# Key/value projection, query/gate projection and forgetting attention joined into one stage

### What is the reference?

```python
h   = rms_norm(x, norm_g) * (1 + scale) + shift          # kv modulation
k, v, f = split(h @ w_kvf, [1024, 2048])                  # 16 heads of 64; f: 16 columns
F   = cumsum(log_sigmoid(f + b_f), axis=tokens)
h   = rms_norm(x, b_pre_g) * (1 + scale_b) + shift_b      # modulation of the layer
q, z = split(h @ w_in, 2);  q = q * 64 ** -0.5
for each block of 128 queries:                            # causal
    logits = q @ k.T + F[t] - F[s]
    o = softmax(logits) @ v
out = (o * silu(z)) @ w_out
```

### What was edited?

One stage `at` takes the place of `pk`, `pb` and attention. The normalized activations are split once, without modulation; the scale goes into the weights before they are split, and shift times weight is summed on VectorE and turned into a bias by small TensorE products. Eight groups of 512 columns follow in the order k, k, q, q, v, z, z, v. V is computed by token, with the activations as the stationary operand, so it needs no transposes. The gates are one tile of fp32 matmuls. Attention's buffers lie on those of the activations and of spare parts (V of group 7 is computed last). During the last group, pair 0 and the halves of pair 1 that the rough logits read are loaded, and the rough logits of the first three units are made.

```diff
-def plain_projection(nc, name, s_xnT, s_mod, gain, shift_at, scale_at, w, first_scale, s_split, second, s_second, ...
-def attention(nc, s_K, s_Fp, s_V, s_Q, s_ZT, s_u2T):
+def projections_and_attention(nc, s_xnT, s_mod, kv_gain, kv_w, kv_b_f, b_gain, b_w, s_K, s_V, s_F, s_Q, s_ZT, s_u2T):
+    GROUPS = [("k", 0), ("k", 1), ("q", 0), ("q", 1), ("v", 0), ("z", 0), ("z", 1), ("v", 1)]
+    EARLY = 8
+    PER_TILE = ITEM_END[2] // EARLY
+    ROUGHS = {s - EARLY: range(s * PER_TILE, (s + 1) * PER_TILE) for s in range(EARLY)}
...
+        h_high, h_low = (st.sb(n, [P, NB, KC, BLK], F32R) for n in ("h_high", "h_low"))
+        w_high, w_low = (st.sb(n, [P, KC, BLK], F32R) for n in ("w_high", "w_low"))
...
+        K1, K2 = ([halves(h_high[:, 2 * s + a]) for s in range(2)] for a in range(2))
+        Q1, Q2 = ([halves(h_low[:, 2 * s + a]) for s in range(2)] for a in range(2))
...
+        def split_steps(x):
+            kind, g, t, n = x
+            if g == LAST or n != NB - 1 or kind == "f":
+                return []
+            if kind == "v":
+                return [(g + 1, s) for s in range(TPG)] if t == TPG - 1 else []
+            return [(g + 1, s) for s in ([0, 1] if t == 1 else [t] if t > 1 else [])]
...
+                if e == last_event + 1:
+                    w_split.wait(sp, 2 * TPG * (LAST + 1) - 1)
...
+                    for n in range(NB):
+                        load_one(sp, 0, n)
...
+                if e == last_event + 3:
+                    for n in range(NB):
+                        load_two(sp, 0, n)
+                        load_values(sp, 0, n)
+                if e == last_event + 5:
+                    for n in range(NB):
+                        load_one(sp, 1, n)
...
+            def feature_tile(g, t, n):
...
+                for k in range(KC):
...
+                    mm(Y[b % NB], w_high[:, k, at], h_high[:, n, k], start=k == 0, stop=False)
+                    mm(Y[b % NB], w_high[:, k, at], h_low[:, n, k], start=False, stop=False)
+                    ins = mm(Y[b % NB], w_low[:, k, at], h_high[:, n, k], start=False, stop=k == KC - 1)
...
+            def token_tile(g, i):
...
+                    if i == 0 and k % (KC // 2) == 0:
+                        for t in range(TPG):
+                            w_split.wait(pe, 2 * (g * TPG + t) + k // (KC // 2))
+                    mm(Y[b % NB], h_high[:, n, k, at], w_high[:, k], start=k == 0, stop=False)
+                    mm(Y[b % NB], h_high[:, n, k, at], w_low[:, k], start=False, stop=False)
+                    ins = mm(Y[b % NB], h_low[:, n, k, at], w_high[:, k], start=False, stop=k == KC - 1)
...
+            def gate_tile():
...
+                for k in range(KC):
+                    for h in (h_high, h_low):
+                        for n in range(NB):
+                            ins = mm(Y[F_BLOCK % NB][n * SB:(n + 1) * SB], wg_scaled[:, k], h[:, n, k].bitcast(F32),
+                                     start=k == 0 and h is h_high, stop=k == KC - 1 and h is h_low)
...
+            def bias(g):
...
+                if GROUPS[g][0] == "v":
+                    ins = mm(total, ones[:, :], acc[:, :], start=True, stop=True)
+                else:
+                    for t in range(TPG):
+                        ins = mm(total[:, t:t + 1], acc[:, t * P:(t + 1) * P], ones[:, 0:1], start=True, stop=True)
...
+            for g, (kind, _) in enumerate(GROUPS):
+                if g:
+                    bias(g)
+                for t in range(TPG):
+                    for n in range(NB):
+                        if kind == "v":
+                            token_tile(g, t * NB + n)
+                        else:
+                            feature_tile(g, t, n)
+                        slot = t * NB + n - TPG * NB
+                        if g == LAST and slot in ROUGHS:
+                            for j in ROUGHS[slot]:
+                                rough_logits(j)
...
+            def scale_raw(g):
+                acc_ok.wait(act, g)
+                for k in range(KC):
+                    ins = a.activation(wraw[:, k], wraw[:, k], ACT.Copy, scale=scale_of(g)[:, k:k + 1])
+                raw_scaled.done(ins)
+
+            def split(g, s):
+                raw_scaled.wait(act, TPG + g - 1)
+                for half in range(2):
+                    at = part(s, half)
+                    w_rounded.done(a.activation(w_high[:, at[0], at[1]], wraw[:, at[0], at[1]], ACT.Copy))
```

More of the change, by code:

```diff
@@ L100, in make_identity @@
                        pattern=[[-1, P]], channel_multiplier=1).then_inc(sem, 1)
[L103 to L168, removed]
@@ L1805, in attention @@
         minus_top = st.sb("minus_top", [2 * NQ, P], F32R)
[L1806 to L1809 removed]
+        halves = lambda x: x.rearrange("p k t -> p (k t)").rearrange("p (h t) -> p h t", h=2)
+        K1, K2 = ([halves(h_high[:, 2 * s + a]) for s in range(2)] for a in range(2))
@@ new lines, in projections_and_attention @@
+        Q1, Q2 = ([halves(h_low[:, 2 * s + a]) for s in range(2)] for a in range(2))
+        spare = [wraw[:, :, :].rearrange("p k t -> p (k t)"), parts[:, :, :].bitcast(F32).rearrange("p k t -> p (k t)")]
+        V = [x[:, 0:SEQ].rearrange("p (k d) -> p k d", d=P) for x in spare]
+        Z = [x[:, SEQ:2 * SEQ] for x in spare]
+        sum_v, sum_g, inv, u_buf = (plain[:, 2 * k:2 * k + 2] for k in range(4))
+        ps = st.ps("ps", [P, 8, BLK])
+        logits, rough, o, total = ps[:, 0:3], ps[:, 3:6], ps[:, 6], ps[:, 7]
@@ L1821, in ended @@
+        F_BLOCK = AT["f", 1, 0, 0]
         def ended(R, lag):
@@ L1836, in columns, with weights, scale_of, shift_of @@
             return slice(n * BLK, (n + 1) * BLK)
+        def weights(g):
+            kind, j = GROUPS[g]
+            w = kv_w if kind in "kv" else b_w
+            at = (0 if kind in "kq" else D) + j * BLK
+            return w[:, at:at + BLK].rearrange("(k p) f -> p k f", p=P)
+        def scale_of(g):
+            return cols[:, {"k": 0, "v": 0, "q": 1, "z": 2}[GROUPS[g][0]]]
+        def shift_of(g):
+            return cols[:, {"k": 3, "v": 3, "q": 4, "z": 5}[GROUPS[g][0]]]
+        def freed(eng, b):
+            if b >= 0:
+                (dve_freed if READER[b] == "dve" else act_freed).wait(eng, NTH[b])
@@ new lines, in tile_done, with room @@
+        def tile_done(eng, g, t):
+            bank_full.wait(eng, AT[GROUPS[g][0], g, t, NB - 1])
+        def split_steps(x):
[5 more added lines that the diff above has]
+            return [(g + 1, s) for s in ([0, 1] if t == 1 else [t] if t > 1 else [])]
+        def room(eng, x):
+            e = EVENT_OF[x]
+            if x == EVENTS[e][0] and e >= 2:
+                eng.wait_ge(stored[e % 2], STORED[e - 2])
@@ new lines, in _ @@
+            load_columns(kv_gain, SCALE_KV, SHIFT_KV, 0, 3)
+            for m in range(KC):
+                load_h(m)
+            load_columns(b_gain, SCALE_B, SHIFT_B, 1, 4)
+            for m in range(KC, NB * KC):
+                load_h(m)
+            sp.wait_ge(bits_set, 1)
+            for n in range(NB):
+                sp.dma_start(bf[n * SB:n * SB + BH, :], kv_b_f).then_inc(bf_in, 16)
+            f_event = EVENT_OF["q", 2, 2, 0]
+            last_event = EVENT_OF["v", LAST, 0, 0]
@@ L1942, in _ @@
         def _(pe):
+            mm = nc.tensor.matmul
+            def feature_tile(g, t, n):
+                b = AT[GROUPS[g][0], g, t, n]
+                freed(pe, b - NB)
+                at = slice(t * P, (t + 1) * P)
+                for k in range(KC):
+                    if n == 0 and k % (KC // 2) == 0:
+                        w_split.wait(pe, 2 * (g * TPG + t) + k // (KC // 2))
+                    if g == 0 and t == 0:
+                        h_made.wait(pe, n * KC + k)
+                    mm(Y[b % NB], w_high[:, k, at], h_high[:, n, k], start=k == 0, stop=False)
+                    mm(Y[b % NB], w_high[:, k, at], h_low[:, n, k], start=False, stop=False)
+                    ins = mm(Y[b % NB], w_low[:, k, at], h_high[:, n, k], start=False, stop=k == KC - 1)
+                bank_full.done(ins)
@@ new lines, in gate_tile @@
+            def gate_tile():
+                freed(pe, F_BLOCK - NB)
+                gate_dve.wait(pe, 0)
+                pe.wait_ge(bits_set, 1)
+                for k in range(KC):
+                    for h in (h_high, h_low):
+                        for n in range(NB):
+                            ins = mm(Y[F_BLOCK % NB][n * SB:(n + 1) * SB], wg_scaled[:, k], h[:, n, k].bitcast(F32),
+                                     start=k == 0 and h is h_high, stop=k == KC - 1 and h is h_low)
+                bank_full.done(ins)
@@ L1944, in rough_logits, with gate_bias, gate_carry @@
+            def gate_bias():
+                pe.wait_ge(acc_f_step, 2)
+                for n in range(NB):
+                    ins = mm(total[n * SB:(n + 1) * SB, 8:9], acc_f[:, :], ones[:, 0:1], start=True, stop=True)
+                gate_pe.done(ins)
+            def gate_carry():
```

(191 more changed lines are left out.)

485 lines of the change are left out of this document (197 added, 288 removed).

### What did one profiled run look like?

One profiled execution on the slowest core, in us unless ns is written; L12 is line 12 of the kernel. 1 busy time (PEld: TensorE's weight loads), 2 busy tenths in 40 slices (PEclk: granted clock), 3 DMA queues, 4 the chain that ended last, 5 costly groups with the idle time before them and its releaser, 6 DMA issues. The chain is left out here.

```text
span 3415.4 us, 40926 instructions
## 1 busy us (share of the span) xinstructions
PE 3115.6 (91%) x15182; PEld 2329.9 (68%) x15182; DVE 1782.7 (52%) x2659; ACT 1225.1 (36%) x2102; POOL 1054.2 (31%) x764
## 2 busy tenths in 40 slices
PE   5999899999968997996999959997899999999799
PEld 3766667888867886875888848885455555555487
DVE  4555544656645665555211142211588777778543
ACT  4344445444414553224110141110244445445411
POOL 0489860223235550100000000001254455545410
PEclk8999999999989998998999989998699999999899
DMA  5243422677655664545432154412826333430243
GB/s 211 70 130 108 136 91 63 202 229 213 182 147 195 197 196 154 180 153 166 112 99 75 37 162 123 113 74 76 169 65 152 76 93 90 106 87 11 105 146 118
DMA packets 270101, 436.35 MB, mean 128 GB/s; under 512 B 73214, under 2 KB 170118, under 8 KB 259612
## 3 DMA queue, kind: packets, MB, share of 16 engines
q1 hardware_dynamic: 230812, 332.18, 33.3%
q0 software_dynamic: 23008, 86.08, 8.1%
q10 hardware_dynamic: 16112, 15.86, 1.6%
HBM read 283.10 MB, written 150.82 MB: 127 GB/s over the span
## 5 line engine op out<-in xcount | busy, mean ns | idle before, releaser
L2045 DVE TENSOR_REDUCE at_partial<-at_rough 128x1 f32<-128x512 f32 (+3 forms) x640 | 370.3, 604 | 182.7 <-PE at_rough L1954 138.0
L2133 ACT ACTIVATE at_probs<-at_logits 128x512 f32<-128x512 f32 (+3 forms) x640 | 331.0, 534 | 362.1 <-PE at_logits L1969 311.3
L174 PE MATMUL pa_y<-pa_h_high,pa_w_high 128*128 128x512 f32 x1056 | 422.5, 400 | 12.8 <-ACT pa_acc L840 7.1
L175 PE MATMUL pa_y<-pa_h_low,pa_w_high 128*128 128x512 f32 x1056 | 413.1, 391 | 0.0
L176 PE MATMUL pa_y<-pa_h_high,pa_w_low 128*128 128x512 f32 x1056 | 413.1, 391 | 0.0
L1879 POOL TENSOR_TENSOR at_sum_g<-at_sum_g,at_probs 128x512 f32<-128x512 f32 (+3 forms) x256 | 305.0, 1191 | 236.2 <-ACT at_probs L2133 221.8
L1966 PE MATMUL at_logits<-at_Q,at_K 67*128 67x512 f32 (+3 forms) x640 | 265.2, 414 | 26.2 <-DMA at_Q<-at_minus_top 19.6
L1980 PE MATMUL at_o<-at_probs,at_V 128*64 128x512 f32 (+3 forms) x1280 | 270.8, 545 | 0.0
L1954 PE MATMUL at_rough<-at_K,at_Q 66*128 66x512 f32 (+3 forms) x640 | 242.2, 390 | 15.4 <-DMA at_K<-s_Fp 15.0
L1969 PE MATMUL at_logits<-at_Q,at_K 128*128 128x512 f32 (+3 forms) x640 | 256.2, 400 | 0.0
L174 PE MATMUL pk_y<-pk_h_high,pk_w_high 128*128 128x512 f32 x544 | 217.4, 400 | 31.8 <-POOL pk_ident L99 28.0
(11 more groups left out here) (346 smaller groups left out, 5647.9 us busy)
## 6 DMA issues: line engine op xcount, KB each, us to landing
at_Q<-s_Q SPq DMA_DIRECT2D x96, 256.0 KB, 6.7
s_qkv<-pa_sil POOLq DMA_DIRECT2D x16, 1024.0 KB, 6.6
pa_sil<-s_qkv SPq DMA_DIRECT2D x16, 1024.0 KB
dr_kv<-s_qkv SPq DMA_DIRECT2D x16, 1024.0 KB
s_K<-pk_parts SPq DMA_DIRECT2D x32, 512.0 KB, 8.0
s_Q<-pb_parts SPq DMA_DIRECT2D x32, 512.0 KB, 8.0
at_K<-s_K SPq DMA_DIRECT2D x32, 512.0 KB, 5.7
pa_wraw<-in_a_w_in_dram ACTq DMA_DIRECT2D x15, 1024.0 KB
```

The lines of the kernel that those rows point to most:

```text
L174: nc.tensor.matmul(out, w_high[:, k], h_high[:, k], start=k == 0, stop=False)
L175: nc.tensor.matmul(out, w_high[:, k], h_low[:, k], start=False, stop=False)
L2045: reduced.done(v.tensor_reduce(partial[:, u % 2, h * NQ + sub, grp:grp + 1], rough[:, j % 3, 0:width], AX.X, ALU.max))
L2133: probs_ok.done(a.activation(probs[:, R % 2, t, h, off:BLK], logits[:, l % 3, off:BLK], ACT.Exp))
```

### How long did it take before?

| | before |
|---|---|
| median time | 3414.11 us |
| profiled execution, own time | 3416.97 us |
| its span | 3415.4 us |
| mean granted TensorE clock | 0.954 |
| TensorE (PE) busy | 3115.6 us, 91% |
| VectorE (DVE) busy | 1782.7 us, 52% |
| ScalarE (ACT) busy | 1225.1 us, 36% |
| GpSimd (POOL) busy | 1054.2 us, 31% |

### What was expected?

TensorE was taken to bound both projections and most of attention. The terms 32 + 9 + 52 + 15 - 10 - 6 = 92 us, off 3414, gave 3322, taken as 3320 us, with 3300 to 3347 in 8 of 10 cases.

### What happened to the run time?

Faster: a run takes 2.8% less time than it did.

The changed kernel takes 3318.57 us (median of four, 3306.23 to 3323.32) against 3413.45 us, a ratio of 0.972 with a 95% interval of 0.9705 to 0.9728: 95 us less. The profiled execution took 3323.32 us, its span 3321.7 us, its mean clock 0.962 (before 0.954). It is the slowest of the four, so its trace shows the change at its worst.

A forecast was written before the change was run, and what follows sets the result against it.

The forecast's parts named there:

- The gap of 32 us between the two projection stages: Between the first stage's last projection matmul and the second's first: one start, activation split and stage end vanish, saving 32 us.
- The slow first matmuls of the second stage: Second projection stage: 368 us for 1,536 matmuls that take 358 at 0.233 us; about 9 us of slow start vanish.
- The overlap of attention's start: Attention, 841 us against 781 at steady rate: first loads and 48 rough logits during the last projection group return 52 us.
- The transposes of V: First projection stage: 15 of its 20 us above 380 put down to 128 transposes of V, which vanish.
- A faster pace of every projection matmul: Projections: no such gain was forecast; matmuls were counted at about 0.233 us each at the full clock.
- Gates: Gate projection on TensorE: fp32 matmuls in place of 96 split ones, about even.
- Bias products: Added on TensorE: eight bias products and their waits, costing about 10 us.
- boundaries at V groups: Three group boundaries next to a V group: PE waits for weights scaled, rounded and split into a single buffer, 6 us.
- The remaining start should stay near its old length: Start of the joined projections: rounding without modulation is shorter but weights need scaling, so no change in time was counted.

### Why was the prediction right in its total and where its steps missed?

The main cause: TensorE, which bounds this stretch, no longer stands still between the stages, has less to do, and makes each projection matmul 3% faster because its operands lie otherwise in SBUF. The prediction said 3320 us; 3318.6 were measured. From the first projection matmul to the end of attention the profiled executions take 1557 us against 1644, 87 us less; of the other 7 us between them 5 lie ahead of this stretch, in code that is the same. The terms, as predicted and as the traces show them:

- **The gap of 32 us between the two projection stages goes: held.** Before, TensorE stood still from 1966 to 1997.6 us; after, no wait in the middle of the projections is longer than 2 us. The prediction put it down to "one start, one split of the activations and one stage end". With the second load and split of the activations put back alone the kernel took 3322.3 us against 3318.6, within the spread, and its first seven column groups 657 us against 651. So a second split costs 6 us when TensorE takes each piece as it comes; the gap was the stage's end (12 us), loads with nothing running beside them (8 us) and the wait until eight parts and the first weights were split (12 us).
- **The slow first matmuls of the second stage, 9 us: held.** The second stage took 368 us for 1,536 matmuls, 360 at its own pace of 0.234 us.
- **The overlap of attention's start, 52 us: the step that failed.** The prediction set attention's 841 us against 781 at its steady rate and expected 52 back because loads and 48 rough logits move into the last projection group. After, that group takes 119 us where its 384 matmuls need 87, and attention 786 us more: together 818, so 23 us came back. But they don't come from the overlap: with the overlap undone (loads and rough logits behind the last group) attention took the same 818 us, with the two waits of 9.8 us for the row maxima gone there too, and the kernel took 3329.0 us, only 10 us more than the change. What the overlap hid it lost again: group and attention together took 905 us with it and 906 without. The 48 early rough logits stood in bursts of six behind a block; three PSUM banks hold them, and TensorE waited for VectorE's reductions up to 0.8 us at a time, 6 us in all. With the bursts the granted clock was 0.85 in the last 70 us of the projections and 0.54 in the 30 us behind them. With the same rough logits spread over the contraction steps the clock stayed at 1.00 in both and the kernel took 3301.9 us, 17 us less than the change and 27 less than with no overlap. In that kernel's profiled execution, the fastest of its four, group and attention together took 787 us after subtracting the group's 87: the 54 us are there that the prediction had looked for, though a typical execution has some 8 us less of them.
- **The transposes of V, 15 us: about right.** Sixteen of them took some 1.7 us in the old timeline, 13 us for the eight tiles.
- **A faster pace of every projection matmul: missed altogether.** The prediction took 0.233 us per matmul for both kernels. After, it is 0.2265, 23 us over 3,072 matmuls. The cause is where the split weights lie in SBUF: 96 bytes of padding ahead of them in the new kernel brought the old pace back (3341.8 us, 23 more), and moving them to a multiple of 512 bytes in the old kernel's first stage made the kernel 14 us faster (12 by that stage's pace; the second stage, moved to 32 bytes behind a multiple, gave 1.5). This part of the gain has nothing to do with the joining of stages, and the trace of the kernel before already showed the fast pace, in its first layer.
- **Gates: predicted even, measured 9 us less.** 128 fp32 instructions on four column groups took 13.8 us (1752.2 to 1766.0), where 96 split matmuls at 0.234 took 22.5.
- **Bias products, 10 us, and boundaries at V groups, 6 us: too high, 8 us in all.** The waits at the boundaries are 3.3 us in sum (1.9, and 0.7 twice); the products and the steps to and from them are the rest. The boundary ahead of the last group is counted in its 119 us.
- **"The remaining start should stay near its old length": missed by 11 us.** The pause ahead of the first matmul is the same (27 and 28 us), but 11.7 us of waiting for the first bias follow, with a clock of 0.80 between 1560 and 1600 us. By 1600 us TensorE had lost 17 us since its first matmul (some 111 matmuls in 42.4 us), against 6 before.

The measured sum: 32 + 8 + 23 + 13 + 23 + 9 - 11 - 8 = 89 us, against 87 in the traces. Two large errors, 29 us too much for the overlap and 23 too little for the pace, nearly cancelled, and so did three smaller ones (gates and boundaries 17 us better, start 11 worse). The total was right for partly wrong reasons, and that it was right to 2 us is luck.

On the clock, the Trainium skill says in "TensorE: Matmul & The Clock Gate", "Part 1: The HAM clock gate", that the throttled state is the default and activity releases it. The traces agree where TensorE stood still: 0.57 between 1966 and 1998 us in the kernel before, and 1.00 between 2060 and 2120 us, in full work. What TensorE did here before the clock fell was no long pause but bursts of short ones: it was busy 63.7 of those 70 us. Why it then stayed at the lower level for 24 us, busy throughout, is open.

### What carries over to other kernels?

When foreign work is put into a stretch that TensorE bounds, spread it so thinly that TensorE never waits for the engine behind it; bursts of six with three banks had 6 us of waits in them and cost 17 us (30 between the profiled executions), most of it through the clock. Before stages are joined to save a repeated piece of work, ask which part of the gap is that work: here a second split beside running matmuls cost 6 us of 40, and the stage end, the cold loads and the wait for a first set of split parts were the cost. Before a gain is put down to an overlap, undo the overlap alone: here attention's start was 23 us shorter without it too. Compare the start-to-start pace of the same matmul between kernels, and between stages of one kernel, and try the distance between the two operands in SBUF when it differs. And compare where the changed stretch begins: 5 of the 94 us here lay ahead of it.

### What did the runs show of the hardware?

At the full clock a 128x512 matmul with a 128x128 weight load took 0.234 us from start to start or 0.2265 us, by where its operands begin in SBUF. The offsets below are worked out from the sizes of the buffers; the distance is how far the split weights lie behind the activations, past a multiple of 256 bytes.

| stage | distance | us per matmul |
|---|---|---|
| first layer's projection, both kernels | 0 | 0.227 |
| output projections, both kernels | 0 | 0.227 |
| joined stage | 0 | 0.2267 |
| old first stage, weights moved to a multiple of 512 | 0 | 0.2267 |
| old second stage, weights moved to 32 behind a multiple | 32 | 0.2333 |
| old stages | 96 | 0.2343 |
| joined stage with 96 bytes of padding | 96 | 0.2343 |
| old second stage, everything moved by 32 | 96 | 0.2343 |
| old first stage with 32 bytes of padding | 128 | 0.2333, then 0.2323 |

The weights' own offset doesn't sort these: in the first layer's projection the buffer ahead of the activations has 8,204 bytes, so activations and weights both begin off a multiple of 256, and the pace is the fast one. The distance between the two does: 0 is fast, all others are slow. (In the output projections the weights are the moving operand, and the distance is the one to the stationary activations.) One stage moved both operands together by 32 bytes, at distance 96, and its pace stayed at 0.2343 us. No run tried that at distance 0, and nothing here shows why it is so. The Trainium skill says in "SBUF — State Buffer", "Who interferes with whom", that TensorE reads the moving operand and the weights through two independent ports. The pace of 0.227 or 0.234 us by the distance between the two speaks against a full independence; no run here shows where they meet.

With bursts of small matmuls and waits of at most 0.8 us, 5.8 us in 119, the granted clock was 0.85 in the last 70 us of the projections, a mean of stretches at its levels of 1.2 and 2.4 GHz, and some 24 us at the lower level (2332 to 2356) followed although TensorE was busy in all of them by its records. With the same bursts and a second split of the activations it was 0.88 and then 0.72 over 30 us. Why it stayed low that long was not tried by itself; it did not occur where the bursts were spread.
